# Input and first key/value weights loaded ahead; the shared projection's last two chunks interleaved by steps, with page loads moved forward

**Profile.** One profiled execution on the slowest core, in us unless ns is written; L12 is line 12 of the kernel. 1 busy time (PEld: TensorE's weight loads), 2 busy tenths in 40 slices (PEclk: granted clock), 3 DMA queues, 4 the chain that ended last, 5 costly groups with the idle time before them and its releaser, 6 DMA issues.

```text
span 1664.7 us, 31904 instructions
## 1 busy us (share of the span) xinstructions
PE 1552.9 (93%) x11936; PEld 1426.2 (86%) x11936; DVE 923.7 (55%) x2445; ACT 612.4 (37%) x1356; POOL 483.8 (29%) x294
## 2 busy tenths in 40 slices
PE   4599999998799997799999999999999999997997
PEld 1588888997699997799999999999999999986897
DVE  2735555545546325555555655556565565678456
ACT  2433334433215333324434444344443434444113
POOL 0312422223821405354122121221212212149671
PEclk9799999999799988999999999999999999999999
DMA  9323233332612144401021130211101111133832
GB/s 337 105 83 110 105 108 108 124 124 90 225 62 77 39 166 128 115 27 36 22 59 36 30 86 25 82 36 30 35 24 33 36 35 31 26 98 100 266 128 102
DMA packets 82594, 145.16 MB, mean 87 GB/s; under 512 B 19170, under 2 KB 54146, under 8 KB 82274
## 3 DMA queue, kind: packets, MB, share of 16 engines
q1 hardware_dynamic: 69210, 128.64, 23.8%
q10 hardware_dynamic: 10288, 8.46, 1.6%
q0 software_dynamic: 2944, 6.04, 1.3%
HBM read 128.96 MB, written 19.35 MB: 89 GB/s over the span
## 4 chain that ended last, share of the span: by engine, by line
PE 86%; DVE 5%; issue 2%; ACT 2%; DMA 2%; SPq 1%; ACTq 0%; POOL 0%; DVEq 0%
PE PS L1061 16%; PE PS L1063 16%; PE PS L1062 16%; PE PS L1336 10%; PE PS L1349 10%; PE PS L1316 5%; PE PS L1317 4%; PE PS L1455 2%; PE PS L1326 2%; DMA WR<-sw_v 1%; PE PS L1278 1%; PE PS L1345 1%; DMA MT<-causal 1%; PE PS L1298 1%; ACT PT L1692 1%
## 5 line engine op out<-in xcount | busy, mean ns | idle before, releaser
L1061 PE MATMUL PS<-HT_r,WR_r 128*128 128x344 f32 x1344 | 447.6, 333 | 19.9 <-DVE XT_r L1885 14.3
L1063 PE MATMUL PS<-HT_r,WR_r 128*128 128x344 f32 x1344 | 432.7, 322 | 0.0
L1062 PE MATMUL PS<-XT_r,WR_r 128*128 128x344 f32 x1344 | 432.4, 322 | 0.0
L692 POOL TENSOR_TENSOR WR_r<-WR,ONE 128x1024 fp32r<-128x1024 f32 x60 | 116.6, 1944 | 1011.4 <-DMA WR<-w_b 582.5
L1684 ACT ACTIVATE PB<-PB,NM 128x257 f32<-128x257 f32 (+9 forms) x384 | 248.8, 650 | 146.2 <-DVE NM L2081 146.0
L1061 PEld LDWEIGHTS PS<-HT_r,WR_r 128*128 128x128 f32 x1344 | 256.3, 191 | 22.2 <-issue 21.5
L1062 PEld LDWEIGHTS PS<-XT_r,WR_r 128*128 128x128 f32 x1344 | 256.4, 191 | 0.0
L1063 PEld LDWEIGHTS PS<-HT_r,WR_r 128*128 128x128 f32 x1344 | 255.7, 190 | 0.0
L2094 DVE COPY PT<-PS 128x256 f32<-128x256 f32 (+2 forms) x192 | 121.5, 633 | 202.4 <-PE PS L1336 202.3
L1336 PE MATMUL PS<-CST,PB 128*128 128x128 f32 (+1 forms) x1360 | 211.3, 281 | 5.4 <-ACT PT L1692 3.0
L1692 ACT ACTIVATE PT<-PS 128x512 f32<-128x512 f32 (+2 forms) x192 | 104.2, 543 | 287.8 <-PE PS L1336 287.7
(11 more groups left out here) (312 smaller groups left out, 2371.8 us busy)
## 6 DMA issues: line engine op xcount, KB each, us to landing
WR<-w_ada SPq DMA_DIRECT2D x64, 512.0 KB, 5.2
WR<-w_b SPq DMA_DIRECT2D x32, 512.0 KB, 3.4
WR<-w_a SPq DMA_DIRECT2D x17, 512.0 KB, 4.2
STR<-scratch SPq DMA_DIRECT2D x128, 48.0 KB, 1.9
XT<-x SPq DMA_DIRECT2D x8, 516.0 KB, 8.3
HT<-x SPq DMA_DIRECT2D x8, 516.0 KB, 7.3
HT<-x_mid SPq DMA_DIRECT2D x8, 516.0 KB, 4.8
STR<-scratch SPq DMA_DIRECT2D x128, 32.0 KB, 2.0
```

Source lines behind the costliest of these rows:

```text
L1061: pe.matmul(out, hw[:, k, :], high, start=(k == 0), stop=False)
L1062: pe.matmul(out, hw[:, k, :], low, start=False, stop=False)
L1063: return pe.matmul(out, lw[:, k, :], high, start=False, stop=(k == NC - 1))
```

**Starting point.**

| what | value |
|---|---|
| median of three runs | 1666.62 us |
| the profiled execution, its own time | 1666.47 us |
| its span in the trace | 1664.7 us |
| TensorE (PE) busy | 1552.9 us, 93% |
| VectorE (DVE), ScalarE (ACT), GpSimd (POOL) busy | 923.7, 612.4, 483.8 us |
| mean granted TensorE clock | 0.97 |
| chain that ended last | PE 86%, DVE 5%, issue 2%, ACT 2%, DMA 2% |

**Task.**

```python
def modulate(x, g, shift, scale):
    return rmsnorm(x, g) * (1 + scale) + shift

# layer A: windowed attention (128) with sinks and T5 bias
shift, scale, gate = split(silu(c) @ w_ada + b_ada, 3)
q, k, v, z = split(modulate(x, g, shift, scale) @ w_in)
x = x + gate * ((attend(q, k, v) * silu(z)) @ w_out)

# shared side: one projection gives K and V of three branches (six chunks of 128)
cmp, sel, win = (modulate(x, g_kv, shift_kv, scale_kv) @ kv_w_in)
comp = silu((blocks_of_32(cmp) + pos) @ w1) @ w2     # k and v, for the prompt and the paged cache

# layer B: compressed, selected and sliding branches, gated
q, z, gl = split(modulate(x, g_b, shift_b, scale_b) @ w_in_b)
x = x + gate_b * (sum_branches(sigmoid(gl) * o_branch * silu(z)) @ w_out_b)
y = rmsnorm(x, g_final)
```

**Patch.** In the head, x goes onto the queue right after c, with a semaphore per pair of chunks; the first key and value weights go next, into tiles of their own, and are split first; the constants follow. TensorE takes the mean square before the bias rows, and VectorE sums the squares before its other small work. The first two loads of layer A's further weights are issued together. In the shared projection the last two chunks are taken step by step (one eighth of chunk 5, one of chunk 6, in turn), and ScalarE and VectorE modulate each eighth for layer B as soon as both chunks have read it. The loads of the pages for the first two stages, of W1 and of the gate weights are issued earlier, in part between the modulations on ScalarE. The decode columns for layer B are computed early into a tile of their own. The position product is cut in two halves, and the gate product stands between the two transposes of values.

```diff
@@ -730,7 +742,9 @@
 
             cm_numbers = compression_numbers(pool, 1)
             pool.wait_ge(sem("ones"), 2)
-            splits(0, N_Q0)
+            split_parts((sem("head_in"), 48), 0, *head_chunk(0))
+            split_parts((sem("head_in"), 48), 2, *head_chunk(1))
+            pool.wait_ge(sem("mod_lo"), NC)
             splits(N_Q0, N_Q0 + 1, WRU)
             splits(N_Q0 + 1, N_Q0 + 6)
             pool.wait_ge(sem("lin_ev"), 1)
@@ -755,8 +769,11 @@
             pool.wait_ge(sem("mod_lo"), 3 * NC)
             for k in range(2, 6):
                 split_kv(k)
-            splits(N_GL, N_B0 + 1)
-            for st in range(6):
+            splits(N_GL, N_GL + 1)
+            for st in range(2):
+                compression_pages(pool, 1, st, cm_numbers)
+            splits(N_B0, N_B0 + 1)
+            for st in range(2, 6):
                 compression_pages(pool, 1, st, cm_numbers)
             splits(N_B0 + 1, N_B + 1)
             pool.wait_ge(sem("kv_stored"), 96)
@@ -808,14 +825,17 @@
         @block.sync
         def _(sp):
             sp.dma_start(CT[:, :, :], t["c"]).then_inc(sem("c_in"), 16)
+            for c in range(NC):
+                sp.dma_start(XT[:, c, :], t["x"][:, c, :]).then_inc(sem(f"x_in{c // 2}"), 16)
+            sp.dma_start(PGT[:, :], t["pages"]).then_inc(sem("pages_in"), 16)
+            for c in range(2):
+                sp.dma_start(head_chunk(0)[0][:, :, c * HDIM:(c + 1) * HDIM], t["w_a0"][c, :, :, 0:HDIM]).then_inc(sem("head_in"), 16)
+            sp.dma_start(head_chunk(1)[0], t["w_a0"][2]).then_inc(sem("head_in"), 16)
+            sp.dma_start(TAB[:, :], t["table"]).then_inc(sem("table_in"), 16)
+            sp.dma_start(ONEHOT, t["onehot"]).then_inc(sem("table_in"), 16)
+            sp.dma_start(CAUSAL, t["causal"][:, PAST:NBIAS]).then_inc(sem("table_in"), 16)
             sp.dma_start(CST[:, :], t["const"]).then_inc(sem("const_in"), 16)
             sp.dma_start(VEC[:, :], t["vec"]).then_inc(sem("vec_in"), 16)
-            for c in range(NC):
-                sp.dma_start(XT[:, c, :], t["x"][:, c, :]).then_inc(sem(f"x_in{c % 2}"), 16)
-            sp.dma_start(TAB[:, :], t["table"]).then_inc(sem("table_in"), 16)
-            sp.dma_start(Mf[0:32, 0:NBIAS], t["onehot"]).then_inc(sem("table_in"), 16)
-            sp.dma_start(Mf[:, 2048:2048 + NBIAS], t["causal"]).then_inc(sem("table_in"), 16)
-            sp.dma_start(PGT[:, :], t["pages"]).then_inc(sem("pages_in"), 16)
             for s in range(8):
                 sp.dma_start(slot(s), t["w_ada"][s]).then_inc(sem(f"w_full{s}"), 16)
             for s in range(8):
@@ -832,20 +852,9 @@
                 sp.dma_start(slot(n % 2, base), src).then_inc(sem(f"w_full{n % 2}"), 16)
 
 
-            sp.wait_ge(sem("ada_group"), 3)
-            def weights_of_keys(n, w, k):
-
-                if n >= 2:
-                    sp.wait_ge(*done(n - 2))
-                for c in range(2):
-                    src = w[k + c, :, :, 0:HDIM]
-                    sp.dma_start(slot(n % 2)[:, :, c * HDIM:(c + 1) * HDIM], src).then_inc(sem(f"w_full{n % 2}"), 16)
-
-            weights_of_keys(0, t["w_a0"], 0)
-            weights(1, t["w_a0"][2])
             sp.wait_ge(sem("ada_group"), 4)
-            sp.wait_ge(sem("w_full0"), loaded(0))
             sp.dma_start(slot(0, WRU), t["w_a"][0]).then_inc(sem("w_full0"), 16)
+            sp.dma_start(slot(1), t["w_a"][1]).then_inc(sem("w_full1"), 16)
 
             def strip(it, s, c0, c1, dst, name):
 
@@ -953,19 +961,25 @@
             weights_kv(4, 5)
             sp.wait_ge(*done(N_KV + 2))
             weights_kv(5, 7)
-            sp.wait_ge(*done(N_KV + 4))
-            sp.dma_start(WR[:, 4096:8192], t["w1"]).then_inc(sem("w1_in"), 16)
+            sp.wait_ge(sem("w_full0"), loaded(N_KV + 4))
+            sp.dma_start(slot(N_GL % 2), t["w_gl"]).then_inc(sem("w_full0"), 16)
             sp.dma_start(W2, t["w2"]).then_inc(sem("w2_in"), 16)
-            sp.wait_ge(sem("lin_ev"), L_KV + 6)
-            sp.dma_start(t["o_kv"][2], KDs[:, 2, :]).then_inc(sem("kv_stored"), 16)
-            sp.dma_start(t["o_kv"][4], KDs[:, 3, :]).then_inc(sem("kv_stored"), 16)
+            sp.wait_ge(*done(N_KV + 3))
+            sp.dma_start(WR[:, 4096:6144], t["w1"][:, 0:2048]).then_inc(sem("w1_in"), 16)
+            sp.wait_ge(sem("lin_ev"), L_KV + 4)
             sp.dma_start(t["o_kv"][0], PB[:, 0, :]).then_inc(sem("kv_stored"), 16)
             sp.dma_start(t["o_kv"][1], PB[:, 1, :]).then_inc(sem("kv_stored"), 16)
+            sp.dma_start(t["o_kv"][2], KDs[:, 2, :]).then_inc(sem("kv_stored"), 16)
             sp.dma_start(t["o_kv"][3], PB[:, 2, :]).then_inc(sem("kv_stored"), 16)
+            for st in range(2):
+                compression_pages(sp, 0, st, cm_numbers)
+            sp.wait_ge(*done(N_KV + 4))
+            sp.dma_start(WR[:, 6144:8192], t["w1"][:, 2048:4096]).then_inc(sem("w2_in"), 16)
+            sp.wait_ge(sem("lin_ev"), L_KV + 6)
+            sp.dma_start(t["o_kv"][4], KDs[:, 3, :]).then_inc(sem("kv_stored"), 16)
             sp.dma_start(t["o_kv"][5], QTf[:, 0:TOK]).then_inc(sem("kv_stored"), 16)
-            weights(N_GL, t["w_gl"])
             weights(N_B0, t["w_b"][1])
-            for st in range(6):
+            for st in range(2, 6):
                 compression_pages(sp, 0, st, cm_numbers)
             sp.wait_ge(sem("gl_ev"), 2)
             for s in range(2):
@@ -1155,10 +1169,13 @@
                                          start=(n % 2 == 0), stop=(n % 2 == 1))
                 last.then_inc(sem("d_qk"), 1)
 
+            pe.wait_ge(sem("ones"), 1)
+            mean_square("a", NC - 2)
+            mean_square("a", NC - 1)
             pe.wait_ge(sem("table_in"), 48)
             for a in range(3):
-                last = pe.matmul(PS[:, 5 + a, 0:384], TAB[:, :],
-                                 Mf[0:32, a * 384:(a + 1) * 384], start=True, stop=True)
+                last = pe.matmul(PS[:, 1 + a, 0:384], TAB[:, :],
+                                 ONEHOT[:, a * 384:(a + 1) * 384], start=True, stop=True)
             last.then_inc(sem("row_mm"), 1)
 
             pe.wait_ge(sem("silu_c"), 1)
@@ -1175,12 +1192,8 @@
                 if i == NADA0 // 4 - 1:
                     for g in range(i):
                         turn_group(g)
-                if i == 2:
-
-                    pe.wait_ge(sem("ones"), 1)
+                if i == 1:
                     pe.wait_ge(sem("bias_row"), 1)
-                    mean_square("a", NC - 2)
-                    mean_square("a", NC - 1)
                 for s in range(4):
                     pe.wait_ge(sem(f"w_full{4 * (i % 2) + s}"), i // 2 * 16 + 16)
                 w4 = w_slots[:, 4 * (i % 2):4 * (i % 2) + 4]
@@ -1416,29 +1431,55 @@
             product(1, N_KV + 1, None, kv_parts(1), 0)
             product(0, N_KV, 2, kv_parts(0), 1)
             product(1, N_KV + 1, None, kv_parts(1), 1)
-            for k in range(2, 6):
+            for k in range(2, 4):
                 pe.wait_ge(sem("lin_ev"), L_KV + k - 1)
                 product(k % 2, N_KV + k, None, kv_parts(k))
+
+            def last_two():
+
+                def step_of(n, k):
+                    for a in range(3):
+                        cols = slice(a * THIRD, (a + 1) * THIRD)
+                        last = three_passes(PS[:, 3 * (n % 2) + a, 0:THIRD], kv_parts(n), HTR[:, k, cols], XTR[:, k, cols], k)
+                    return last
+
+                pe.wait_ge(sem("w_split"), 2 * (N_KV + 4) + 2)
+                pe.wait_ge(sem("lin_ev"), L_KV + 3)
+                step_of(4, 0)
+                for k in range(1, NC):
+                    last = step_of(4, k)
+                    if k == NC - 1:
+                        last.then_inc(sem("lin_mm"), 1)
+                    if k == 1:
+                        pe.wait_ge(sem("w_split"), 2 * (N_KV + 5) + 2)
+                        pe.wait_ge(sem("lin_ev"), L_KV + 4)
+                    step_of(5, k - 1).then_inc(sem("kv_step"), 1)
+                step_of(5, NC - 1).then_inc(sem("lin_mm"), 1)
+
+            def position(k, bank):
+
+                for b in range(16):
+                    last = pe.matmul(PS[:, bank, 0:1], W1[:, k, b, :], VEC[:, V_POS + 16 * k + b:V_POS + 16 * k + b + 1],
+                                     start=(b == 0), stop=(b == 15))
+                last.then_inc(sem("pc_mm"), 1)
+
+            last_two()
+            pe.wait_ge(sem("w1_in"), 16)
+            position(0, 7)
             pe.wait_ge(sem("lin_ev"), L_KV + 6)
             turn_values(PB[:, 2, :])
+            product(0, N_GL, 3)
             pe.wait_ge(sem("vt_ev"), 4)
             turn_values(QTf[:, 0:TOK])
-
-            pe.wait_ge(sem("w1_in"), 16)
-            pe.wait_ge(sem("w2_in"), 16)
-            for k in range(2):
-                for b in range(16):
-                    last = pe.matmul(PS[:, 3, k:k + 1], W1[:, k, b, :], VEC[:, V_POS + 16 * k + b:V_POS + 16 * k + b + 1],
```

(170 more changed lines are left out.)

21 lines of the change are left out of this document (11 added, 10 removed).

**After the run.** The edit saved 1.3% of the run time.

| | before | after |
|---|---|---|
| median (four runs each) | 1665.91 us (1664.87 to 1667.59) | 1644.67 us (1639.55 to 1645.6) |
| ratio | | 0.9874, 95% interval 0.985 to 0.9898 |
| profiled execution, its span | 1664.7 us | 1639.55 us, 1637.8 us |
| TensorE busy | 1552.9 us, 93% | 1548.5 us, 95% |
| mean granted TensorE clock | 0.97 | 0.977 |

The change takes 21.2 us off, 1.3%. TensorE does the same work (11,936 matmuls in both), so what went is time in which it stood still, and a little in which it ran at the lower of its two clock levels (1.2 and 2.4 GHz).

What follows compares the result with a forecast made beforehand. TensorE, busy for 93% of the span, was taken to set the end, so its late start and standstills count. Head 8 plus shared projection 21 made 29 us, less 4 us for waits: 1642 us, range 1630 to 1656 us.

Steps and rivals of the forecast that it cites:

- The term behind the projection: From the shared projection's end to the first compression matmuls: layer start near 627 us, 21 us earlier.
- the one for the head: Before the first projection matmul: modulation 6 us earlier plus 2 to 4 us from small VectorE operations, about 8 us.
- 4 us had been taken off for waits: Whole kernel: 4 us subtracted from the 29 us sum for waits that close again behind the gain.
- the squares follow the loads: Head: with x first and a wait per pair of chunks, mean square near 19 us, a gain of 15 us.
- the modulation begins near 52 us: Head: last modulation weights, gated by slots and 13.6 MB of loads, become the limit; start 6 us earlier than 58.07 us.
- the small decode operations: Head: VectorE operations on decode columns, 2.38 us each beside GpSimd's weight splits; earlier splits may save 2 to 4 us.
- the work left was put at 20 us: Behind the projection: position product, gate product and transposes on TensorE, estimated at 20 us at full clock.
- TensorE waited for the modulation: Behind the projection: the modulation TensorE waited for moves under the last two chunks, page loads go ahead too.
- page turning paces the compression stages as before: From the first compression layer on: page turning on ScalarE paces the stages as before.
- the way to the other side: Strongest counter-case: ScalarE's page issues, 9 MB in 35 us, and a TensorE stall eat both gains; 1671 us; slower 0.03.
- the late split of the first query chunk: Head, part of the counter-case: this split stalls TensorE and helps eat the gain; no size of its own.

Runs made afterwards that it cites:

- second session: Later timing session of the follow-up runs; the unaltered changed kernel took 1639.67 us there, the kernel before 1664.2 us, ratio 0.985.

**Why the prediction was right in its total, and where a term was off.**

The prediction of 1642 us holds: 1644.67 us was measured (1639.67 us in the second session), from 1665.91 us. The main cause is that TensorE no longer stands still behind the shared projection, since layer B's modulation on ScalarE and VectorE now runs under the projection's last two chunks and leaves these engines free for what TensorE needs next. In the 40.6 us from the projection's end to the first compression matmuls TensorE was idle for 12.3 us; the changed kernel has 0.8 us in 26.7 us. With the modulation held back to the end of the projection the stretch was 40.1 us again and the time rose by 12.5 us, from 1639.67 to 1652.18 us. That run also held back the page loads, which wait for the modulation, so it shows that the new order needs the overlap, and not what the overlap alone is worth. The whole part at the projection by itself gave 15.8 us. The second cause is the head, 10.1 us by itself. The two add up to 25.9 us where both together gave 24.5 us in the same session.

That the total came out as well as it did is in part luck. The term behind the projection was 7 us too large, the one for the head 1.5 to 2 us too small, and 4 us had been taken off for waits that did not come back.

Point by point:

- That the squares follow the loads, with the mean square near 19 us: right, it starts at 16.90 us instead of 34.54 us.
- That most of this is not kept and the modulation begins near 52 us: right in size (53.07 us), half right in its reason. The loads of the modulation weights do hold TensorE until 36.37 us. But VectorE also lost 6.65 us: four of its products took 11.30 us beside GpSimd's splits, four others 4.65 us. The splits, moved away from the decode columns, had come to lie beside these. With the splits held back until VectorE was through, both groups took 4.65 us, and the first projection matmul came at 55.07 us instead of 56.8 us only, as TensorE then ran its turns and the last group of modulation matmuls without a gap from 36.3 to 48.8 us.
- That the small decode operations get rid of GpSimd's splits and 2 to 4 us more go: right, and a little small. From the parameters to the first projection matmul passed 66.25 - 58.07 = 8.2 us before and 56.80 - 53.07 = 3.7 us after.
- That the head brings 8 us: 9.45 us in the trace, 10.1 us as a change of its own.
- That the stretch behind the projection shrinks by 21 us: this term is mis-sized, it measured 13.9 us. The idle time went almost completely, but the work left was put at 20 us, at full clock. It is 25.9 us of busy TensorE at a mean granted clock of 0.80, and 25.9 x 0.80 = 20.7 us: the amount of work was right and the clock was not. The two halves of the position product took 4.58 + 4.13 = 8.7 us, where the 10.65 us before at a granted clock of 0.64 come to 6.8 us at full clock. What a product costs should have been taken at the clock that the trace shows around it (0.75 to 0.82 in the kernel before), not at the full one.
- That TensorE waited for the modulation: this misread the trace. The longest wait of the kernel before in that stretch, 3.8 us, ended 0.1 us after GpSimd had split the gate weights (626.92 and 627.02 us), which had landed late, behind the stores; the first modulated eighth had been there since 617.2 us. The next longest, 3.5 us, was for the first turned pages. The gate weights, now loaded ahead, were never put back alone, so their share of the 12.3 us is open.
- That page turning paces the compression stages as before, and the gain is kept: right. TensorE's longest wait there is for ScalarE's turned pages, 4.8 us in both kernels. From the first compression matmuls to the end pass 1016.3 us before and 1016.6 us after, within 1.7 us in all eight traces. The 4 us that were taken off for waits that close again did not go there. They covered part of the 7 us by which the term before was too large.
- That the way to the other side is through ScalarE's page issues and the late split of the first query chunk: neither did harm of that size. The late split costs one wait of 2.9 us (1.3 us before), the page issues nothing measurable: with the loads of the first two stages put back where they were, the stretch was 25.8 us instead of 26.2 to 26.7 us. The early page loads brought nothing that these runs can tell from zero either.

The traces' 26.9 us are 9.45 us in the head, 13.9 us behind the projection and 3.8 us between the two, where the change does next to nothing. The medians' gain of 21.2 us is smaller because the traced execution was the fastest of four. The 3.8 us are no part of the gain that can be counted on: a second trace of the same kernel had the same head and the same stretch behind the projection, and 4.7 us more between them. These come from places that the change doesn't touch: a granted clock of 0.58 instead of 0.86 from 175 to 187 us, a wait for VectorE of 5.2 us instead of 1.7 us in layer A's decode part, and 0.85 instead of 1.00 behind it. What makes the clock differ between two executions of one kernel is open.

**What to carry to other kernels.**

Where a product waits for elementwise work on its input, look whether the product before it can be reordered so that it releases that input piece by piece: two products taken in step by their common dimension free each piece early, and the elementwise work runs under them. Count the idle time of the limiting engine in the stretch as what can be gained, and price the work that remains at the clock the trace shows. Where a wait's releaser is not named, look for the operation that ends just ahead of it; here it was the split of late weights and not the product's other input. Loads put forward gain nothing where the engine that would use them is busy with other work up to that time.

**What the runs showed of the hardware.**

Elementwise operations of VectorE on SBUF were slowed by GpSimd's elementwise operations beside them, down to waiting for their whole length: 128x64 operations, a cast with one operand among them, took 1.78 to 2.42 us, each ending with the GpSimd operation next to it, and 0.20 to 0.23 us without one. The 128x1032 products took 2.8 us each (11.30 us for four) beside the splits and 1.16 us alone. The Trainium skill, SBUF — State Buffer, section "SBUF: two separate sides", says that the shared pair of ports is an exclusive lock: whichever of GpSimd's operation and a VectorE operation in a 2-port mode or with two SBUF inputs starts first holds it for the whole instruction, and the other blocks. The trace agrees, with the 2.11 us for an operation of 0.23 us that ended 0.08 us after GpSimd's.

The position product, single-column matmuls, 64 of them, ran at a granted clock of 0.64 in the kernel before, though TensorE was busy without a gap in it. The clock was 1.00, the level of 2.4 GHz, up to 615 us, though TensorE had worked only 2.39 of the 4.8 us ahead of the product; it fell between 615 and 617 us and stayed at 0.50, the level of 1.2 GHz, to the product's end at 623.3 us, with the engine busy all the time. Windows there:

```profile
612.60:615.00 2.40, 2.40 (x25) 2.40 (x23) 1.05 (x5) 2.32 (x3) 0.00 (x0) 1.00 1.03 411
...
617.00:619.00 2.00, 2.00 (x11) 2.00 (x11) 1.00 (x2) 1.97 (x3) 0.00 (x0) 0.50 1.02 271
```

The product took 10.65 us there and 13.45 us with only the head changed.

Two executions of one kernel on a single core differed by 4.8 us at the end of the shared projection, through the granted clock and one longer wait, in stretches that are the same code. A difference of that size between two single profiles shows nothing about a change; the lengths of the stretches that it touches do.
